# Two transformer blocks on one core: first projections computed from scale alone, output projection in two passes, store in four parts

## The diff under test

- The order of the first tiles becomes: two projection tiles, four scale tiles, four shift tiles, a third projection tile. `x` and `c` are requested at once, `consts` later by GpSimd; the matrix of ones is set by GpSimd instead of being read.
- The first two projection tiles are multiplied by `x * rstd * A4` (scale only), chunk by chunk. The shift of a chunk stands as two more columns (256 and 257) beside it, and its product with the weights is added when the banks are read (`first_take`). The third tile is done the same way. For the value tile `h` with its shift is written in place.
- The output projection of every mixer is split: its first two tiles are taken together over the first four chunks (`out_first`, called before or between the transposes), and then over the rest.
- In the first two mixers the first four transposes and that first pass join the fill, the spare matmuls are gone, and the fill is taken two steps at a time from step 18.
- In the attention of the first mixer `AB_ROWS` says how many rows of modulation a step computes, instead of one in each.
- The store of the result is four transfers of two chunks, instead of one.

```diff
-    out += mods(0, 0, 0, 8)
+    t_tiles(("ab",), AB_T[:4])
+    out += mods(0, 0, 4, 8) + mods(0, 0, 0, 4)
...
+AB_ROWS = (2, 2, 1, 2, 1, 2, 0, 0, 0, 0, 0, 0, 0, 0, 1, 1, 2, 1, 1, 1, 1)
+OUT_BANK = ((2, 3, 0, 1), (2, 7, 0, 4), (2, 3, 0, 1), (2, 3, 0, 1))
...
+            def out_first(s, m, ks):
...
+                for n, kc in enumerate(ks):
+                    q.wait_ge(s_ol, 8 * m + n + 1)
+                    for b, h, l in two:
+                        for c in range(2):
+                            a = slice(1024 * c + kc * 128, 1024 * c + kc * 128 + 128)
+                            t = mm3(banks[b][:, 256 * c:256 * c + 256], h[:, a], l[:, a], HH[:, kc, :], HL[:, kc, :],
+                                    n == 0 and c == 0, n == KC - 1)
...
+                    yield
...
+            def first_tiles():
...
+                for kc in range(KC):
+                    q.wait_ge(s_fh, kc + 1)
+                    for o, h, l, off in two:
+                        a = slice(off + kc * 128, off + kc * 128 + 128)
+                        mm(o, h[:, a], HHX[:, kc, :], start=(kc == 0), stop=False)
+                        mm(o, l[:, a], HHX[:, kc, :], start=False, stop=False)
+                    q.wait_ge(s_fl, kc + 1)
+                    for o, h, l, off in two:
+                        a = slice(off + kc * 128, off + kc * 128 + 128)
+                        t = mm(o, h[:, a], HLX[:, kc, :], start=False, stop=(kc == KC - 1))
...
             def mixer_ab(s):
-                drain(proj_T(0, AB_T[:AB_PRE], 0, (0, 1, 2, 3), lambda kc: (s_hl, 8 * s + kc + 1)),
-                      proj_M(0, AB_M[:1], 0, (2, 3)))
+                first_tiles()
+                drain(proj_M(0, AB_M[:1], 0, (7,), lambda kc: (s_hl, kc + 1)))
...
                     yield from compressed()
-
+                    yield from transposed(0, range(4), (2, 3))
+                    for _ in range(4):
+                        next(early)
+                        yield
+
+                early = out_first(s, 0, range(KC))
                 f = fill()
-                weave(attend(ab_steps(), 0), filled(f, 2))
+                weave(attend(ab_steps(), 0), quicker(f, 18))
                 drain(f)
-                drain(transposed(0))
+                drain(transposed(0, range(4, 8), (4, 5, 6, 7), 4), early)
                 out_proj(s, 0)
...
                 weave_before(attend(hy_steps(m), m), filled(f, 2))
                 drain(f)
-                drain(transposed(m, range(4), n0=4))
-                out_proj(s, m, (4, 5, 6, 7, 0, 1, 2, 3))
+                early = out_first(s, m, (4, 5, 6, 7, 0, 1, 2, 3))
+                for _ in range(4):
+                    next(early)
+                drain(transposed(m, range(4), (4, 5, 6, 1), 4), early)
+                out_proj(s, m)
...
+                for c in range(KC):
+                    i = SHIFT0 + c // 2
+                    w = raw[i % RAW][:, D * (c % 2):D * (c % 2) + D]
+                    q.wait_ge(s_raw[i % RAW], 16 * (i // RAW + 1))
+                    e.tensor_tensor_reduce(out=w, in0=w, in1=CB[:, :], scale=1.0, scalar=0.0, op0=ALU.mult, op1=ALU.add,
+                                           accum_out=MODP[:, c:c + 1]).then_inc(s_row, 1)
...
+                    stt(HL[:, c, :], ab.XR[c], A4[:, c:c + 1], HH[:, c, :].bitcast(F), ALU.mult, ALU.subtract)
...
-                weave(attend(ab_steps(), 0, after), with_side(f))
+                weave(attend(ab_steps(), 0, after), with_side(quicker(f, 18), AB_ROWS))
...
-            e.dma_start(out, X[:, :, :]).then_inc(s_out, 16)
-            q.wait_ge(s_out, 16)
+            for c in range(0, KC, 2):
+                q.wait_ge(s_x, 56 + c + 2)
+                e.dma_start(out[:, c:c + 2, :], X[:, c:c + 2, :]).then_inc(s_out, 16)
+            q.wait_ge(s_out, 64)
```

More of the change, by code:

```diff
@@ L23 @@
 RAW = 4
+SCALE0, SHIFT0, THIRD = 2, 6, 10
 SPL = 3
@@ L432, in build @@
             ab.P = att_pool(ph)
+            ab.XR = [t[:, 256 * k:256 * k + 256] for t in ab.P.s + ab.P.p[:2] for k in range(2)]
         with ExitStack() as ph:
@@ L576, in weave_before, with quicker @@
                 going = next(main, 0) is None
+        def quicker(gen, after, by=2):
+            for n in itertools.count():
+                for _ in range(by if n >= after else 1):
+                    if next(gen, gen) is gen:
+                        return
+                yield
         def exp_ln_tables(e):
@@ L584, in tensor @@
             at = Bag()
-            at.tile = 8
+            at.tile = 0
             rel = {b: [] for b in range(8)}
@@ L1000, in fill @@
                     yield from proj_M(1, CD_M[2:], 2, (2,))
+                    yield from quicker(transposed(1, range(4), (7, 2)), 0, 2)
+                    for _ in range(4):
+                        next(early)
+                        yield
+                early = out_first(s, 1, (0, 1, 2, 3) + tuple(4 + c for c in STICK_OUT))
                 f = fill()
[L1003 to L1006, removed]
+                weave(stick(), f)
+                drain(f, early)
+                out_proj(s, 1)
             def hybrid(s, layer):
@@ L1150, in scalar @@
             at = Bag()
-            at.tile, at.split = 0, 8
+            at.tile, at.split = 0, 0
             def split_high(upto):
@@ L1247, in out_proj @@
             def out_proj(s):
-                for t in range(4):
+                next_tile()
+                next_tile()
+                for m in range(4):
+                    q.wait_ge(s_y, 8 * s + m + 1)
+                    square(2 * s + 1, m, Y[:, m, :])
+                for t in (2, 3):
                     k = next_tile()
@@ L1325, in mixer_ab, with first_take @@
                 e.dma_start(ab.SM[:, 0:8], sinks.partition_broadcast(128)).then_inc(s_sk, 16)
+                def first_take(ns):
+                    for n in ns:
+                        t = copy(SH0[:, n:n + 1], banks[n][:, S:S + 1], scale=1.0 if n < 4 else 0.125)
+                    t.then_inc(s_sh0, 1)
+                    q.wait_ge(s_sh0, 1 if n < 4 else 2)
+                    for n in ns:
+                        o, how = banks[n][:, 0:S], dict(bias=SH0[:, n:n + 1])
+                        if n < 2:
+                            t = e.activation(ab.KV[:, n, :], o, ACT.Identity, **how)
+                        elif n < 4:
+                            t = e.activation(ab.K[:, n - 2, :], o, ACT.Identity, **how)
+                        else:
+                            t = e.activation(blocks(ab.QA[:, n - 4, :]), backwards(o), ACT.Identity, scale=0.125, **how)
+                        t.then_inc(s_take, 1)
                 def take(n, o):
[L1328 to L1331, removed]
                     if n < 8:
@@ L1339, in take_m, with first_high @@
                     return ab.VM[:, qt, 256 * n:256 * n + (256 if n == 0 else 152)]
-                drain(proj_T(AB_T[:AB_PRE], 0, take, (0, 1, 2, 3), True), proj_M(AB_M[:1], 0, take_m, (2, 3)))
+                def first_high(c):
+                    q.wait_ge(s_xr, c + 1)
+                    q.wait_ge(s_a4, 1)
+                    copy(HH[:, c, :], ab.XR[c], scale=A4[:, c:c + 1]).then_inc(s_fx, 1)
+                for c in range(3):
+                    first_high(c)
+                for c in range(KC):
+                    q.wait_ge(s_m0, c + 1)
+                    copy(HHX[:, c, S:S + 2], MOD[:, c:c + 1].to_broadcast([128, 2])).then_inc(s_fh, 1)
+                    e.activation(Y[:, c, :], ab.XR[c], ACT.Identity, scale=A4[:, c:c + 1],
+                                 bias=MOD[:, c:c + 1]).then_inc(s_fy, 1)
+                    if c + 3 < KC:
+                        first_high(c + 3)
+                    if c == 5:
+                        split_high(THIRD)
+                at.tile = THIRD
+                split_high(THIRD + 1)
+                for c in range(KC):
+                    if c < KC - 1:
+                        q.wait_ge(s_ft, c + 1)
+                    else:
+                        q.wait_ge(s_grp, GRP_END[SPLIT[THIRD]])
+                    q.wait_ge(s_fy, c + 1)
+                    copy(HH[:, c, :], Y[:, c, :]).then_inc(s_hh, 1)
+                first_take(range(4))
+                next_tile()
+                first_take((4, 5))
+                drain(proj_M(AB_M[:1], 0, take_m, (7,)))
                 def gates():
@@ L1384, in mixer_ab @@
                 f = fill()
-                weave(attend(ab_steps(), 0, after), f)
+                weave(attend(ab_steps(), 0, after), quicker(f, 18))
                 drain(f)
-                drain(transposed(0))
+                drain(transposed(0, range(4, 8), (4, 5, 6, 7), 4))
                 out_proj(0)
@@ L1576, in scalar @@
             e.dma_start(OH, onehot).then_inc(s_tab, 16)
-            at.tile = 8
+            split_high(1)
             q.wait_ge(s_x0, 16)
@@ L1580, in scalar @@
                 square(0, c, X[:, c, :])
+            q.wait_ge(s_in, 16)
+            rstd(0)
+            q.wait_ge(s_look, 1)
```

(58 more changed lines are left out.)

143 lines of the change are left out of this document (104 added, 39 removed).

## The program it belongs to

```python
def first_block(x, c, ...):
    for layer in range(DEPTH):
        shift, scale, gate = jnp.split((c @ mod_w[layer, 0] + mod_b[layer, 0])[:, None, :], 3, axis=-1)
        h = rms_norm(x, norm_w[layer, 0, 0]) * (1.0 + scale) + shift
        y = mixer_ab(h, ...) if layer % 2 == 0 else mixer_cd(h, ...)   # projections, attention, w_out
        x = x + gate * rms_norm(y, norm_w[layer, 0, 1])
        shift, scale, gate = jnp.split((c @ mod_w[layer, 1] + mod_b[layer, 1])[:, None, :], 3, axis=-1)
        h = rms_norm(x, norm_w[layer, 1, 0]) * (1.0 + scale) + shift
        x = x + gate * rms_norm(swiglu(h, ffn_w_in[layer], ffn_w_out[layer]), norm_w[layer, 1, 1])
    return x

def second_block(x, ...):
    for l in range(2):
        m = hybrid_mixer(rmsnorm(h, mix_pre_norm[l]), ...)    # attention and gated linear attention, w_out
        h = h + rmsnorm(m, mix_post_norm[l])
        f = (silu(n @ w_gate) * (n @ w_up)) @ w_down          # n = rmsnorm(h, ffn_pre_norm[l])
        h = h + rmsnorm(f, ffn_post_norm[l])
    return h
```

## Baseline

| what | value |
|---|---|
| median of three | 1428.47 us |
| the profiled execution's own time | 1430.32 us |
| its span in the trace | 1428.6 us |
| TensorE (PE) busy | 1326.1 us, 93% |
| VectorE (DVE) busy | 972.0 us, 68% |
| ScalarE (ACT) busy | 656.2 us, 46% |
| bytes read | 255.29 MB, 179 GB/s over the span |
| chain that ended last | PE 68%, DVE 15%, ACT 9%, issue 5%, DMA 3% |
| PE waits for `consts` at the start | 24.4 us |

### One profiled run, no edit

How to read it: one execution, slowest core, us unless ns; L and a number is a source line. 1 busy time by engine, 2 the same in 40 slices (tenths; PEclk the granted TensorE clock), 3 DMA queues, 4 the chain that set the end, 5 groups by cost and what they waited for, 6 DMA issues and landing times.

```text
span 1428.6 us, 24801 instructions
## 1 busy us (share of the span) xinstructions
PE 1326.1 (93%) x10456; PEld 1269.8 (89%) x10456; DVE 972.0 (68%) x1620; ACT 656.2 (46%) x1004; POOL 23.0 (2%) x48
## 2 busy tenths in 40 slices
PE   2799799999998999999999988999999998999996
PEld 1788599999987878999998978999999897899996
DVE  5567968986577667876558575776557765776644
ACT  1434245544344445544446454554445454554432
POOL 0000000000000000000000000000000000000000
PEclk9878799999999999999999999999999999999999
DMA  9936535876636653554463423454454432355351
GB/s 382 327 122 259 194 118 209 298 272 220 214 137 245 234 177 119 205 190 150 166 222 119 149 103 118 147 204 162 151 198 169 153 120 89 131 197 198 129 183 51
DMA packets 41195, 258.24 MB, mean 181 GB/s; under 512 B 4587, under 2 KB 6795, under 8 KB 16508
## 3 DMA queue, kind: packets, MB, share of 16 engines
q1 hardware_dynamic: 34320, 211.53, 41.5%
q0 software_dynamic: 5856, 42.21, 8.2%
q10 hardware_dynamic: 908, 2.91, 0.5%
HBM read 255.29 MB, written 1.08 MB: 179 GB/s over the span
## 4 chain that ended last, share of the span: by engine, by line
PE 68%; DVE 15%; ACT 9%; issue 5%; DMA 3%; SPq 0%; DVEq 0%; ACTq 0%
PE bank L593 21%; PE bank L595 20%; PE bank L594 20%; DVE t L1611 7%; PE bank L598 5%; ACT t L1163 3%; DVE t L1614 3%; DMA t<-wall 3%; DVE t L1641 3%; ACT t L1172 2%; ACT t L1311 1%; DVE t L1904 1%; PE bank L844 1%; PE bank L814 1%; DVE t L1919 1%
## 5 line engine op out<-in xcount | busy, mean ns | idle before, releaser
L593 PE MATMUL bank<-t 128*128 128x256 f32 (+3 forms) x2864 | 819.4, 286 | 17.9 <-DVE t L1614 8.7
L595 PE MATMUL bank<-t 128*128 128x256 f32 (+3 forms) x2864 | 811.3, 283 | 0.0
L594 PE MATMUL bank<-t 128*128 128x256 f32 (+3 forms) x2864 | 810.6, 283 | 0.0
L1611 DVE TENSOR_TENSOR t<-t 128x256 f32<-128x256 f32 (+8 forms) x575 | 588.2, 1036 | 285.4 <-ACT t L1163 228.1
L593 PEld LDWEIGHTS bank<-t 128*128 128x128 f32 x2864 | 543.9, 190 | 24.1 <-issue 15.0
L594 PEld LDWEIGHTS bank<-t 128*128 128x128 f32 x2864 | 545.1, 190 | 0.8
L595 PEld LDWEIGHTS bank<-t 128*128 128x128 f32 x2864 | 544.0, 190 | 0.3
L1163 ACT ACTIVATE t<-t 128x2048 fp32r<-128x2048 f32 (+3 forms) x213 | 365.4, 1717 | 91.8 <-PE bank L595 83.3
L598 PE MATMUL bank<-t 128*128 128x256 f32 (+8 forms) x1658 | 262.8, 323 | 56.4 <-DMA t<-consts 24.4
L598 PEld LDWEIGHTS bank<-t 128*128 128x128 f32 (+2 forms) x1658 | 210.1, 194 | 89.0 <-DMA t<-consts 24.4
L1172 ACT ACTIVATE t<-t 128x256 fp32r<-128x256 f32 (+1 forms) x138 | 61.6, 446 | 228.1 <-DVE t L1611 130.4
(11 more groups left out here) (84 smaller groups left out, 277.7 us busy)
## 6 DMA issues: line engine op xcount, KB each, us to landing
t<-wall SPq DMA_DIRECT2D x150, 1024.0 KB, 4.8
t<-wall SPq DMA_DIRECT2D x64, 704.0 KB, 4.1
t<-wall POOLq DMA_DIRECT2D x40, 1024.0 KB, 5.4
t<-wall SPq DMA_DIRECT2D x6, 512.0 KB, 3.7
t<-scratch SPq DMA_DIRECT2D x1, 2048.0 KB, 10.0
t<-wall SPq DMA_DIRECT2D x2, 576.0 KB, 3.8
t<-xin ACTq DMA_DIRECT2D x1, 1024.0 KB, 9.5
out<-t SPq DMA_DIRECT2D x1, 1024.0 KB, 3.9
```

The lines of the kernel that those rows point to most:

```text
L593: e.matmul(out, lh, rh, start=first, stop=False, skip_group_check=True)
L594: e.matmul(out, lh, rl, start=False, stop=False, skip_group_check=True)
L595: return e.matmul(out, ll, rh, start=False, stop=last, skip_group_check=True)
L1611: return e.tensor_tensor(out, a, b, op)
```

## Expected

The weight stream was taken to bound the kernel until 31 us and limit the start, with VectorE busy 26.7 of 30 us in the first attention. 14 + 9 + 3 + 8 + 1.5 = 35 us; predicted 1394 us, range 1382 to 1408.

## Timing with the edit

New time over old: 0.9886, so faster.

| | before | after |
|---|---|---|
| median of four | 1428.90 us | 1413.65 us |
| range | 1427.88 to 1430.63 | 1407.19 to 1416.53 |
| span of the profiled execution | 1428.6 us | 1410.7 us |

The ratio is 0.9886, with a 95% interval of 0.985 to 0.9922: 15 us faster, where 35 were forecast. The four executions of the changed kernel have mean granted clocks of 0.970, 0.969, 0.978 and 0.967, and the one at 0.978 is the fastest. They spread over 9.3 us and those of the kernel before over 2.8, but thirteen further executions of the kernel before, measured beside the experiments, spread over 9.1 us (1424.09 to 1433.21) as well.

What follows compares the result with a forecast made beforehand.

Steps and rivals of the forecast that it cites:

- The start, counted as 14 us: Before the first attention: reordered tiles let attention start near 52 us instead of 69, 17 us, of which 14 were counted.
- the first projections were put at the pace of the transfers: At the start: projections follow the shift tiles, 10 us of transfers after about 24 us, and end near 37 us.
- a discount of 3 us: At the start: 17 us counted as 14, since bias, consts and side tiles crowd the stream and VectorE takes two rows.
- The first attention and its end, counted as 9 us: First mixer: VectorE, busy 26.7 of 30 us, does 18 rows instead of about 27; transposes and matmuls leave the tail; 9 us.
- the rows moved out of this attention cost nothing: Later stages: rows moved out of the first attention land where TensorE bounds and cost nothing.
- The way to the other side: First two mixers: VectorE waits for side tiles, TensorE loses clock without spares; gain gone, 1433 us; slower 0.03.
- 3 counted: Second mixer: the change gives about 3 us.
- 8 counted together: Two hybrid mixers: 48 useful matmuls fill TensorE's 4.2 us wait before the transposes, 4 us each, 8 in all.
- The store, counted as 1.5 us: End of the kernel: four-part store leaves 256 KB after the last chunk instead of 1 MB that took 3.9 us; 1.5 us.

## Looking back

### Why the prediction was wrong

The forecast was 1394 us, a gain of 35; measured were 1413.65 us, a gain of 15 (17.9 in the two profiled executions). The direction was right and the sum was not. The main cause is one place: the start and the first attention were counted as 23 us and gave 7.9, by the first mixer's output statistics at 206.8 us before and 198.9 after. Of the 17.6 us that are missing in the traces, 9.4 are missing at the start of the attention, 5.7 in the attention and its end, and 2.5 behind them.

**The start, counted as 14 us, gave 4.6.** The forecast had the attention start at 52 us, from the order of the tiles and TensorE's 96 matmuls; it started at 64.4, where it was 69.0 before. The failed step is the first one: the first projections were put at the pace of the transfers, ending near 37 us, and they ended at 48.6. From there to the attention it took 15.8 us, where 15 were counted. Two limits stood in the way.
- VectorE's line. The shift rows began at 29.5 us behind VectorE's scale rows and multiplications, where the forecast had the scale rows done by 24, and came every 1.84 us: 1.2 us for the row and the rest for pieces that VectorE and ScalarE hand to each other, with VectorE busy 19.4 of 20 us.
- The full stream. It was named as a reason for a discount of 3 us. With the DMA engines full in both kernels until 60 us, one projection tile, which VectorE must split before the first step, landed 18.45 us after its request, at 58.9 us; 2 MB of side tiles and 2 MB of bias had been requested shortly before it. The changed kernel had moved 23.1 MB by 60 us and the one before 21.9 MB. A new order of the same bytes starts the first work earlier, but not the stage that needs nearly all of them.

With shift rows of half length alone, attention started 1.0 us earlier, since the tile landed only 1.0 us earlier though it was requested 2.9 earlier. With the side tiles held back alone, it started 1.8 us earlier. With both it started 4.75 us earlier, at 59.6 us. That leaves 7.6 us to the forecast's 52, which no run takes apart.

**Even that lead did not last.** In the kernel with both edits, attention step 14 started at 115.1 us, against 115.3 in the changed kernel, and the total was 1412.5 us. What happens before 64 us is therefore a poor measure of the gain at the end.

**The first attention and its end, counted as 9 us, gave 3.3** (the lead goes from 4.6 at its first step to 7.9 at the output). The failed step is that VectorE alone was taken to bound this attention, from one busy share over 130 to 160 us, so that work could be added to TensorE's line at no cost.
- From step 1 to step 14, in an attention where steps 7 to 14 now compute no rows of modulation, 5.0 us were gained. With one row in every step again the output came 5.2 us later, where nine rows of 1.15 us are 10 us. A part of that can be the clock, which was at half for 7 us more in that trace. The total was 1413.1 us, the same.
- From step 19 to step 24 8.3 us were lost: 16.7 us before, 25.0 after. There the rest of the fill is taken two pieces at a time, and TensorE, in its order, waits for the fill's chain over the other engines (2.95 us for VectorE at one place) before it serves the attention; VectorE then waits 3.18 us for TensorE at one step. TensorE was busy 9.6 of 10 us from 156 to 166, at a granted clock of 0.50. With the fill one piece at a time, and transposes and first pass back behind the attention, the last step started 9.4 us earlier and the output came 2.6 us earlier, with a total of 1409.9 us. The moved transposes and matmuls themselves came only at 167 and 171 us, behind the last step's start, so the trace lays the loss on the paired fill; no run undoes the pairing alone.
- Between steps 14 and 19 another 2.7 us went, at full clock in both traces, and no run explains them. From step 24 to the output 9.3 us came back.

The forecast also held that the rows moved out of this attention cost nothing in stages that TensorE bounds. The runs do not decide that: the second mixer took 133.4 us without them and 134.9 with them, but with 3.4 and 10.2 us at half clock.

**The clock.** The way to the other side named a loss of clock. It is there, but TensorE was at half clock before the change as well: the mean was 0.969 before and 0.970 after in the profiled executions. In the changed kernel the clock stood at half, 1.2 GHz, from 144.1 to 168.0 us. TensorE had been busy 3.9 of the 6 us before it fell, and its longest idle stretch there (2.95 us) came after the fall. By the Trainium skill, "TensorE: Matmul & The Clock Gate", Part 1, the clock has two levels, and activity of the array releases the lower one. The next run agrees with that: with 68 spare matmuls of 256 columns in that stretch TensorE was busy 16.00 of 16 us from 140 to 156, there was no half clock from 106 to 444 us, and the mean rose to 0.978 to 0.983. The changed kernel shows that the busy time of the trace is not the whole of it: from 150 to 166 us TensorE was busy 15.6 of 16 us, and the clock stayed at 0.50. The kernel with the spares took 1423.65 us, since they took some 27 us of TensorE. What the clock alone is worth in this attention stays open. Nor does it explain the spread between executions: the fastest of four had the highest mean, but the kernel before took 1424.09 us at 0.966 and 1430.17 at 0.967.

**The other mixers came out as counted, in part by luck, less a give-back that was not.** The second mixer gained 3.15 us (3 counted), the hybrid mixers 3.0 and 5.2 us (8 counted together). The wait of 4.2 us before the transposes of each hybrid mixer, with TensorE held up by VectorE, has gone, and 48 matmuls stand in its place. But the 5.2 are not all the change's. In the second hybrid mixer TensorE stood at half clock for 6.8 us before and not at all after; in the first for 10.2 us in both. The same code took 116.7 us without half clock, 118.2 with 3.4 us of it and 120.8 with 10.2. By these rows 6.8 us are worth some 2.8 us (an estimate), and at the same clock the two mixers gained about 3.0 and 2.4 us, 5.4 of the 8.

From each mixer's output to the next statistics the changed kernel is slower, by 0.95, 1.46, 0.86 and 0.87 us, 4.1 in all. The chain shows what is new there: the low part of the next tile now stands directly behind VectorE's last read of the output,

```profile
539.30 0.42 DVE t L1965
539.72 2.20 DVE t L1759
```

where before it was split ahead of that read. In the second and the hybrid mixers TensorE's last projection matmul was followed by the statistics after 2.1 us before and 1.2 us after: 0.9 us of each gain was a delayed split, and was paid back. That this is the whole give-back was not tested by itself.

**The store, counted as 1.5 us, gave 1.4**: 16.5 us of lead at the last statistics and 17.9 at the end of the span. A part of 256 KB landed 2.4 us after its issue, the whole 1 MB took 3.9.

### What to carry to other kernels

When a stream of weights is full, count the bytes that must have landed before a stage can start, not only those before its first instruction, and look for the tile that an in-order engine must split ahead of that stage. Moving work into an attention pays where the trace shows its engine waiting at that very place, as before the hybrid transposes. Work that goes back and forth between engines holds an in-order engine even where that engine has room, so spread such pieces over the steps and look at the spacing of the steps afterwards. An early lead is worth little until it is seen again behind the stage that follows, so read the same milestone in both traces all the way to the end before adding up terms. Beside each stage note how long TensorE stood at half clock in either trace: here that alone made 2.8 us of a gain of 5.2 (an estimate).

### What was not expected of the hardware

Asking for a tile 2.9 us earlier into a full set of DMA engines (share 1.04, 392 GB/s) brought it 1.0 us earlier: its time from request to landing rose from 18.45 to 20.35 us, where the median over the whole kernel is 4.8 us.

A spare matmul of 128x256 in plain f32 shows as two records and took 0.40 us at the full granted clock, while the projection matmuls of 128x256, with fp32r operands, follow each other in 0.12 us. A filler of this kind is no cheap way to hold the clock.
